# The bias table of a decoder block: one transfer from a padded row in place of two through DRAM, and its place in GpSimd's queue

## The chip, the cores and the metric

One NeuronCore of a Trainium2 chip runs the whole program. The metric is the device time of one execution in microseconds. The kernel is written in Bass, with every engine's program and every semaphore wait by hand.

## The reference

A decoder block on `x` (256 tokens x 1024), float32:

```
h = rmsnorm(x, mix_norm);  z = h @ w_in              # pool, q, k, v, indexer q/k/w, two gates
y_pool = pool_mixer(z_pool, pool_w, pool_scale) @ w_branch_pool      # trailing means over 2, 4, 8, 16 tokens
score  = sum_h wi * relu(qi . ki); each query keeps its top 64 causal keys
logits = q . k / 8 + table[rel_bucket(t - s)]        # T5 relative bias: a 32 x 8 table, 8 heads
y_attn = softmax(logits over the kept keys) @ v @ w_branch_attn
x = x + (sigmoid(gate0) * y_pool + sigmoid(gate1) * y_attn) @ w_out
x = x + moe(rmsnorm(x, ffn_norm))                    # 32 experts, top 4, clamped SwiGLU, w1 1024x2048, w2 1024x1024
out = rmsnorm(x, final_norm)
```

The bias depends on the distance t - s and the head alone. So for each head there is one row of values over distance, and the 128 x 256 tile of a block of queries is that row shifted by one element from partition to partition.

## The kernel before

**The first part (to about 180 us).** The weights of all the projections come in 52 pieces of 512 KB or less, two to a slot of a ring of seven slots (`ring`), loaded by SP (`load`, L326), which waits for a slot's former pieces to be used up (`low_ready`). Each piece is split into a high part `wh` by ACT (`high`, L490) and a low part `wl` by DVE (`low`, L702), and PE makes three matmuls of each product (`three`, L1024 to L1026). Each engine's order is written out by hand in a loop over pieces n = 0 to 51, with the other work hung in at fixed n: `indexer_scores`, the top-k steps (`take_quarter`), `pooling` after piece 21 and `mixing` after piece 23 on PE, `softmax_in` on DVE from n = 23, `group_out(4)` on ACT at n = 27. ACT and DVE run at most four pieces ahead of PE (`LOOK`, `piece_used`).

**What the change touches.** PE multiplies the bias table by a one-hot matrix of buckets (L1199, at n = 1), and DVE copies the result of 8 heads x 256 distances to `skew`, partitions 0 to 7 (L831). GpSimd (POOL) then sends it through DRAM: to one row of 2048 floats (`row_dram`, L413), from there to 128 equal rows (`skew_dram`, L415), and back to SBUF as `bias` with a row step one short of a row, so that partition p starts p elements earlier (L418). DVE adds `bias` to the logits from `softmax_in(0)` on, which waits for `bias_loaded` and for both masks (`keepm_ready`). The place of `skew` in SBUF is later taken by `gates`, so ACT's `group_out(4)` waits until `skew` is saved. GpSimd's queue also carries `band` (the twelve 128 x 128 matrices of the trailing means, wanted by `pooling`, L1113 to L1115), `poolw` and `pscale` (wanted by `mixing`, L1123), four masks (`causal`, L424), and small loads for the router. It executes in order: a wait in its program holds everything behind it.

**The experts (from about 190 us).** Each expert needs 12 chunks of 1 MB. SP loads 384 of them into 21 places, later 16 (L350), each after a count that says that the place's former contents are used: counts of the first part for the first 21, `chunks_used` of PE afterwards. PE multiplies up (L1289), transposes, and multiplies down (L1331).

Of the kernel before, what the change touches and what calls it, by code (L numbers as in the profile page):

```python
# [69 lines left out]

K_ID, K_TRI, K_ONE, K_IOTA, K_FOLD, K_BAND = 0, 128, 256, 384, 448, 488
N_CONST = K_BAND + 12 * 128

R_MASK, R_COMB, R_COUNT = 5, 9, 11


def hybrid_block(nc, x, mix_cols, w_in, pool_w, pool_scale, w_bp, w_ba, rel_bias, w_out,
# [7 lines left out]
    with ctx:  # L85
        def sem(name):
            return ctx.enter_context(nc.semaphore(name))
# [99 lines left out]
        ring = new("ring", FRING * SLOT).rearrange("p (r n) -> p r n", r=FRING)  # L187
        o_gates = top[0]
        gates = new("gates", TB * 2 * D).rearrange("p (i b c) -> p i b c", i=2, b=TB)
        skew = at("skew", o_gates, SEQ)[0:NH, :]  # L190
        o_split = top[0]
        wh = new("wh", LOOK * PIECE, f32r).rearrange("p (i n) -> p i n", i=LOOK)
        wl = new("wl", LOOK * PIECE, f32r).rearrange("p (i n) -> p i n", i=LOOK)
# [12 lines left out]
        YSUM = bank[4:8]  # L206


        row_dram = nc.dram_tensor("row_dram", (1, NH * SEQ), f32, kind="Internal").ap()

        skew_dram = nc.dram_tensor("skew_dram", (P, NH * SEQ), f32, kind="Internal").ap()


        ring_loaded = [sem(f"ring_loaded{i}") for i in range(FRING)]
# [7 lines left out]
        router_loaded, b1_loaded, b2_loaded = sem("router_loaded"), sem("b1_loaded"), sem("b2_loaded")  # L222
        warm_ready = sem("warm_ready")
        skew_done, skew_ready = sem("skew_done"), sem("skew_ready")
        row_saved, skew_saved, bias_loaded = sem("row_saved"), sem("skew_saved"), sem("bias_loaded")
        squares_ready, var_ready, std_ready = sem("squares_ready"), sem("var_ready"), sem("std_ready")
        rstd_ready, h_ready = sem("rstd_ready"), sem("h_ready")
        tp_done, tp_high, tp_low, tp_evac = sem("tp_done"), sem("tp_high"), sem("tp_low"), sem("tp_evac")
# [174 lines left out]
        @block.gpsimd  # L403
        def _(pool):

            nc.gpsimd.memset(warm, 1.0).then_inc(warm_ready, 1)

            pool.dma_start(band, consts[:, K_BAND:].rearrange("p (m t) -> p m t", t=P)).then_inc(band_loaded, 16)
            pool.dma_start(poolw, pool_w.rearrange("g c d -> c g d")).then_inc(poolw_loaded, 16)
            pool.dma_start(pscale, pool_scale).then_inc(poolw_loaded, 16)  # L410

            pool.wait_ge(skew_ready, 1)
            pool.dma_start(row_dram.rearrange("o (h s) -> (o h) s", h=NH), skew).then_inc(row_saved, 16)  # L413
            pool.wait_ge(row_saved, 16)
            pool.dma_start(skew_dram, row_dram.to_broadcast([P, NH * SEQ])).then_inc(skew_saved, 16)  # L415
            pool.wait_ge(skew_saved, 16)
            skewed = bass.AP(tensor=skew_dram.tensor, offset=P - 1, ap=[[NH * SEQ - 1, P], [SEQ, NH], [1, SEQ]])
            pool.dma_start(bias, skewed).then_inc(bias_loaded, 16)  # L418

            def causal(ready, t, b, fill, done):  # L420

                n = P * (b + 1)
                pool.wait_ge(ready, b + 1)
                nc.gpsimd.affine_select(out=t[:, b, 0:n], in_=t[:, b, 0:n], compare_op=ALU.is_ge, fill=fill,  # L424
                                        base=P * b, pattern=[[-1, n]], channel_multiplier=1).then_inc(done, 1)


            for b in range(TB):
                causal(score_ready, score, b, MASKED, causal_ready)
            causal(kept_ready, keepm, 0, NEG_BIG, keepm_ready)  # L430


            pool.dma_start(gffn, ffn_norm.partition_broadcast(P)).then_inc(gffn_loaded, 16)
            pool.dma_start(wr, w_router.rearrange("(k p) e -> p k e", p=P)).then_inc(router_loaded, 16)
            pool.dma_start(br, b_router.partition_broadcast(P)).then_inc(router_loaded, 16)
            pool.dma_start(gcol, ffn_cols).then_inc(router_loaded, 16)
            causal(kept_ready, keepm, 1, NEG_BIG, keepm_ready)

            for n, q in enumerate(ORDER):
                half = slice(HALF * (q % 2), HALF * (q % 2 + 1))  # L440
                m = hs[:, q // 2, half]
                pool.wait_ge(gated, 4 + n + 1)
                nc.gpsimd.tensor_tensor(m, m, gates[:, 1, q // 2, half], ALU.add).then_inc(merged, 1)

            pool.wait_ge(piece_used, P_WO)
            pool.dma_start(b1s, b1).then_inc(b1_loaded, 16)
            pool.dma_start(b2s, b2).then_inc(b2_loaded, 16)

            pool.wait_ge(chunks_used, gain_free)
            pool.dma_start(gfin, final_norm.partition_broadcast(P)).then_inc(gfin_loaded, 16)  # L450
# [3 lines left out]
        def _(a):  # L454
# [80 lines left out]
            def group_out(g):  # L535

                a.wait_ge(piece_used, P_Q + 4 * (g + 1))
                for b in range(2):
                    src = bank[2 * (g % 2) + b][:, :]
                    pair = src.rearrange("p (b t) -> p b t", b=2)  # L540
                    if g < 2:
                        nc.scalar.activation((qT if g == 0 else kT)[:, 2 * b:2 * b + 2, :], pair, ACT.Copy)\
                            .then_inc(half_evac, 1)
                    elif g < 4:
                        nc.scalar.activation((vv if g == 2 else uu)[:, b, :], src, ACT.Copy).then_inc(half_evac, 1)
                    else:
                        if g == 4:
                            a.wait_ge(row_saved, 16)
                        nc.scalar.activation(gates[:, (g - 4) // 2, b, HALF * (g % 2):HALF * (g % 2 + 1)], src, ACT.Copy)\
                            .then_inc(half_evac, 1)  # L550

# [128 lines left out]
        def _(v):  # L680
# [144 lines left out]
            for n in range(N_PIECES):  # L825
                low(n)
                if n == 1:
                    normed_low()
                elif n == 3:
                    v.wait_ge(skew_done, 1)  # L830
                    nc.vector.tensor_copy(skew, bank[6][0:NH, 0:SEQ]).then_inc(skew_ready, 1)  # L831
                elif n == P_Q + 4:
                    scores()
                elif P_K < n <= P_K + 8:
                    take_quarter((n - P_K - 1) // 4, n % 4 == 0)
                elif n == 27:
                    mixed_low()
                elif n == 49:
                    merged_low((2, 3))

                q, p = n % 4, n // 4
                if 23 <= n < 37:
                    if q == 3:
                        softmax_in(2 * (p - 5))
                    elif q == 0:
                        softmax_in(2 * (p - 6) + 1)
                if 25 <= n < 39 and q in (1, 2):
                    softmax_out(2 * (p - 6) + q - 1)
                if 30 <= n < 43 and q == 2:
                    attended_low(p - 7)  # L850
                if n == 43:
                    for i in range(4):
                        gate_quarter(0, i)
                    for i in range(2):
                        gate_quarter(1, i)
                elif n == 45:
                    merged_low((0, 1))
                    for i in (2, 3):
                        gate_quarter(1, i)
# [564 lines left out]
```

## Time and profile before

| | us |
|---|---|
| median of 3 runs (1139.8 to 1141.71) | 1140.6 |
| the profiled execution | 1140.6 |
| its span | 1138.8 |
| PE busy in the span | 1073.6 (94%) |
| PE weight loads | 471.7 (41%) |
| DVE, ACT, GpSimd busy | 263.3, 200.2, 18.0 |

TensorE's granted clock is given as tenths of full speed, and in the windows as a fraction. The DMA share is the mean busy share of 16 DMA engines; it can come out a little above 1. A timeline row gives start, length (of a merged group from its first start to its last end), engine, line, operation, and in brackets the idle time before it with what ended it. A DMA issue on SP, POOL or ACT is a row of the engine that issues; the time until its data has landed is in the table of DMA issues. The ends of matmuls are modelled: their starts are the better clock.

### The profile page before, as it was taken

Reading aid. Unit: us, or ns where it says so; the run is one execution under the profiler, and the core shown is the slowest. Engines: PE = TensorE matmul, PEld = TensorE weight load, DVE = VectorE, ACT = ScalarE, POOL = GpSimd, SP = SyncE. Lnnn points to the kernel's source line nnn. Section 1 sums busy time; section 2 is a strip of 40 time slices with the busy share of each in tenths; the row PEclk is TensorE's granted clock in tenths of the full one; section 3 lists DMA queues with packets and bytes.
Section 4 is the critical chain, followed back from the end, with each engine's and each line's share of the span. In section 5 each row is a group of like instructions: output and inputs, shape, how many; then the busy total and the mean of one; then the engine's idle time right before and its main releaser. Section 6 shows DMA issues by size and latency. Waiting matters only on the chain.

```text
span 1138.8 us, 13512 instructions
## 1 busy us (share of the span) xinstructions
PE 1073.6 (94%) x5148; PEld 471.7 (41%) x5148; DVE 263.3 (23%) x595; ACT 200.2 (18%) x343; POOL 18.0 (2%) x26
## 2 busy tenths in 40 slices
PE   5999999999999999999999998989898989998996
PEld 5987786333333333333333333333232323233332
DVE  4866574111111111111111111111111111011112
ACT  5556643100100010001000100010000100010002
POOL 1200020000000000000000000000000000000000
PEclk9999999999999999999999999999999999999999
DMA  9954789999999999999999999999999999999995
GB/s 347 335 189 143 263 313 354 364 365 378 416 416 416 415 416 417 418 417 418 418 417 417 417 416 417 416 418 416 418 416 418 415 417 418 417 417 418 417 418 208
DMA packets 85741, 436.94 MB, mean 384 GB/s; under 512 B 7128, under 2 KB 8336, under 8 KB 52688
## 3 DMA queue, kind: packets, MB, share of 16 engines
q1 hardware_dynamic: 84320, 431.55, 94.3%
q0 software_dynamic: 1104, 4.75, 1.1%
q8 instruction: 18, 0.29, 0.1%
q10 hardware_dynamic: 288, 0.25, 0.1%
q14 instruction: 11, 0.09, 0.0%
HBM read 435.47 MB, written 2.11 MB: 384 GB/s over the span
## 4 chain that ended last, share of the span: by engine, by line
PE 53%; SPq 22%; DMA 19%; DVE 3%; issue 2%; ACT 1%; DVEq 0%; ACTq 0%
SPq L350 22%; PE bank L1289 21%; DMA place<-in_w 18%; PE bank L1331 10%; PE bank L1024 4%; PE bank L1025 4%; PE bank L1026 4%; PE bank L1217 3%; PE bank L1340 2%; PE bank L1260 1%; DMA ring<-in_w_in 1%; PE bank L1313 1%; DVE r L977 1%; DVE r L973 1%; DVE r L971 1%
## 5 line engine op out<-in xcount | busy, mean ns | idle before, releaser
L1289 PE MATMUL bank<-place,r 128*64 128x512 f32 x2048 | 456.0, 596 | 22.0 <-DMA place<-in_w 20.9
L1289 PEld LDWEIGHTS bank<-place,r 128*64 128x64 f32 x2048 | 139.9, 137 | 333.9 <-issue 266.2
L1331 PE MATMUL bank<-place,r 128*64 128x512 f32 x1024 | 226.8, 595 | 0.0
L970 DVE TENSOR_SCALAR r<-bank 128x512 f32<-128x512 f32 x32 | 22.1, 692 | 505.6 <-PE bank L1289 505.6
L1331 PEld LDWEIGHTS bank<-place,r 128*64 128x64 f32 x1024 | 70.8, 137 | 153.8 <-issue 153.8
L654 ACT ACTIVATE r<-r 128x512 f32<-128x512 f32 x32 | 20.2, 633 | 547.8 <-DVE r L970 547.8
L982 DVE COPY gffn<-bank 64x512 f32<-64x512 f32 x32 | 22.2, 694 | 277.7 <-PE bank L1331 277.7
L702 DVE TENSOR_TENSOR wl<-ring,wh 128x1024 fp32r<-128x1024 f32 (+1 forms) x52 | 64.2, 1244 | 46.3 <-ACT wh L490 45.7
L1217 PE MATMUL bank<-r 32*64 32x512 f32 x264 | 70.9, 613 | 0.0
L1260 PEld LDWEIGHTS bank<-r,hs 128*128 128x128 f32 x544 | 63.4, 192 | 14.4 <-issue 13.7
L1260 PE MATMUL bank<-r,hs 128*128 128x128 f32 x544 | 68.1, 278 | 0.0
L490 ACT ACTIVATE wh<-ring 128x1024 fp32r<-128x1024 f32 (+1 forms) x52 | 54.0, 1046 | 68.1 <-PE bank L1026 65.4
L666 ACT ACTIVATE gffn<-bank 64x512 f32<-64x512 f32 x32 | 18.9, 591 | 237.7 <-PE bank L1331 237.7
L1340 PE MATMUL bank<-gffn,r 128*128 128x512 f32 x128 | 59.2, 605 | 0.0
L1024 PE MATMUL bank<-wh,hTh 128*128 128x512 f32 x128 | 51.6, 403 | 0.4 <-DVE hTl L721 0.4
L1025 PE MATMUL bank<-wl,hTh 128*128 128x512 f32 x128 | 50.0, 391 | 0.0
L1026 PE MATMUL bank<-wh,hTl 128*128 128x512 f32 x128 | 50.0, 390 | 0.0
L1313 PE MATMUL bank<-cst,r 128*128 128x128 f32 x128 | 20.9, 286 | 23.6 <-DVE r L977 23.6
L1340 PEld LDWEIGHTS bank<-gffn,r 128*128 128x128 f32 x128 | 23.0, 189 | 35.9 <-issue 23.0
L1024 PE MATMUL bank<-hTh,wh 128*128 128x256 f32 x88 | 26.2, 297 | 2.4 <-DVE hTl L711 2.4
L1024 PEld LDWEIGHTS bank<-wh,hTh 128*128 128x128 f32 x128 | 24.0, 188 | 7.2 <-issue 1.5
L640 ACT ACTIVATE r<-bank 128x512 f32<-128x512 f32 x34 | 20.3, 598 | 34.9 <-PE bank L1260 34.9
(176 smaller groups left out, 595.4 us busy)
## 6 DMA issues: line engine op xcount, KB each, us to landing
place<-in_w SPq DMA_DIRECT2D x384, 1024.0 KB, 20.9
ring<-in_w_in SPq DMA_DIRECT2D x16, 1024.0 KB, 13.2
ring<-in_w_out SPq DMA_DIRECT2D x4, 1024.0 KB, 5.0
ring<-in_w_branch_pool SPq DMA_DIRECT2D x2, 1024.0 KB, 5.1
ring<-in_w_branch_attn SPq DMA_DIRECT2D x2, 1024.0 KB, 4.9
ring<-in_w_in SPq DMA_DIRECT2D x2, 768.0 KB, 10.4
xs<-in_x SPq DMA_DIRECT2D x2, 512.0 KB, 5.4
skew_dram<-row_dram POOLq DMA_DIRECT2D x1, 1024.0 KB, 8.0
```

Source lines behind the costliest of these rows:

```text
L350: sp.dma_start(dst, src).then_inc(loaded, 16)
L490: nc.scalar.activation(piece_cols(wh[:, n % LOOK, :], n), ring_piece(n), ACT.Copy).then_inc(high_ready, 1)
L702: nc.vector.tensor_tensor(piece_cols(wl[:, n % LOOK, :], n), ring_piece(n), piece_cols(wh[:, n % LOOK, :], n).bitcast(f32), ALU.subtract)\
L1024: mm(o, ah, bh, start=start and first_in_bank, stop=False, skip_group_check=True)
L1025: mm(o, ah, bl, start=False, stop=False, skip_group_check=True)
L1026: return mm(o, al, bh, start=False, stop=stop, skip_group_check=True)
L1217: mm(bk[part, :], sel[rows, :], b1s[rows, :], start=True, stop=False)
L1260: ins = mm(GATHER[:, k * P:(k + 1) * P], hs[:, b, d], pick[:, b, :], start=b == 0, stop=b == TB - 1)
L1289: ins = mm(bk[part, :], xgT[i // 2 % 2][:, k, own], w[:, c1:c1 + HALF], start=False, stop=k == KD - 1)
L1313: ins = nc.tensor.transpose(GA[:, c * P:(c + 1) * P], act[:, c * P:(c + 1) * P], ident)
L1331: ins = mm(YT[part, :], a_k, w[:, kk, c1:c1 + HALF], start=k == 0, stop=k == KD - 1)
L1340: mm(YSUM[2 * b + c][:, :], gT[:, b * P:(b + 1) * P], ys[:, c, :], start=False, stop=True, skip_group_check=True).then_inc(scattered, 1)
```

## The change

`row_dram` goes. `skew` gets 384 columns in place of 256, the last 128 set to zero by GpSimd, and is written in one DMA from its eight partitions, each repeated 128 times, to a `skew_dram` of 128 rows of 8 x 384 floats. The load of `bias` then takes 8 runs of 256 floats per partition in place of one run of 2048. In GpSimd's program this, `band`, `poolw` and `pscale` move behind three of the masks, and the write waits for twelve pieces to be used. `group_out(4)` waits for the write.

```diff
--- before.py
+++ after.py
@@ -70,6 +70,7 @@
 
 K_ID, K_TRI, K_ONE, K_IOTA, K_FOLD, K_BAND = 0, 128, 256, 384, 448, 488
 N_CONST = K_BAND + 12 * 128
+SKEW = 384
 
 R_MASK, R_COMB, R_COUNT = 5, 9, 11
 
@@ -187,7 +188,7 @@
         ring = new("ring", FRING * SLOT).rearrange("p (r n) -> p r n", r=FRING)
         o_gates = top[0]
         gates = new("gates", TB * 2 * D).rearrange("p (i b c) -> p i b c", i=2, b=TB)
-        skew = at("skew", o_gates, SEQ)[0:NH, :]
+        skew = at("skew", o_gates, SKEW)[0:NH, :]
         o_split = top[0]
         wh = new("wh", LOOK * PIECE, f32r).rearrange("p (i n) -> p i n", i=LOOK)
         wl = new("wl", LOOK * PIECE, f32r).rearrange("p (i n) -> p i n", i=LOOK)
@@ -206,9 +207,7 @@
         YSUM = bank[4:8]
 
 
-        row_dram = nc.dram_tensor("row_dram", (1, NH * SEQ), f32, kind="Internal").ap()
-
-        skew_dram = nc.dram_tensor("skew_dram", (P, NH * SEQ), f32, kind="Internal").ap()
+        skew_dram = nc.dram_tensor("skew_dram", (P, NH * SKEW), f32, kind="Internal").ap()
 
 
         ring_loaded = [sem(f"ring_loaded{i}") for i in range(FRING)]
@@ -222,7 +221,7 @@
         router_loaded, b1_loaded, b2_loaded = sem("router_loaded"), sem("b1_loaded"), sem("b2_loaded")
         warm_ready = sem("warm_ready")
         skew_done, skew_ready = sem("skew_done"), sem("skew_ready")
-        row_saved, skew_saved, bias_loaded = sem("row_saved"), sem("skew_saved"), sem("bias_loaded")
+        skew_saved, bias_loaded = sem("skew_saved"), sem("bias_loaded")
         squares_ready, var_ready, std_ready = sem("squares_ready"), sem("var_ready"), sem("std_ready")
         rstd_ready, h_ready = sem("rstd_ready"), sem("h_ready")
         tp_done, tp_high, tp_low, tp_evac = sem("tp_done"), sem("tp_high"), sem("tp_low"), sem("tp_evac")
@@ -404,18 +403,7 @@
         def _(pool):
 
             nc.gpsimd.memset(warm, 1.0).then_inc(warm_ready, 1)
-
-            pool.dma_start(band, consts[:, K_BAND:].rearrange("p (m t) -> p m t", t=P)).then_inc(band_loaded, 16)
-            pool.dma_start(poolw, pool_w.rearrange("g c d -> c g d")).then_inc(poolw_loaded, 16)
-            pool.dma_start(pscale, pool_scale).then_inc(poolw_loaded, 16)
-
-            pool.wait_ge(skew_ready, 1)
-            pool.dma_start(row_dram.rearrange("o (h s) -> (o h) s", h=NH), skew).then_inc(row_saved, 16)
-            pool.wait_ge(row_saved, 16)
-            pool.dma_start(skew_dram, row_dram.to_broadcast([P, NH * SEQ])).then_inc(skew_saved, 16)
-            pool.wait_ge(skew_saved, 16)
-            skewed = bass.AP(tensor=skew_dram.tensor, offset=P - 1, ap=[[NH * SEQ - 1, P], [SEQ, NH], [1, SEQ]])
-            pool.dma_start(bias, skewed).then_inc(bias_loaded, 16)
+            nc.gpsimd.memset(skew[:, SEQ:SKEW], 0.0).then_inc(warm_ready, 1)
 
             def causal(ready, t, b, fill, done):
 
@@ -430,6 +418,17 @@
             causal(kept_ready, keepm, 0, NEG_BIG, keepm_ready)
 
 
+            pool.wait_ge(piece_used, P_POOL - 4)
+            pool.wait_ge(skew_ready, 1)
+            pool.wait_ge(warm_ready, 2)
+            pool.dma_start(skew_dram.rearrange("p (h s) -> h p s", h=NH),
+                           skew.unsqueeze(1).to_broadcast([NH, P, SKEW])).then_inc(skew_saved, 16)
+            pool.wait_ge(skew_saved, 16)
+            skewed = bass.AP(tensor=skew_dram.tensor, offset=P - 1, ap=[[NH * SKEW - 1, P], [SKEW, NH], [1, SEQ]])
+            pool.dma_start(bias, skewed).then_inc(bias_loaded, 16)
+            pool.dma_start(band, consts[:, K_BAND:].rearrange("p (m t) -> p m t", t=P)).then_inc(band_loaded, 16)
+            pool.dma_start(poolw, pool_w.rearrange("g c d -> c g d")).then_inc(poolw_loaded, 16)
+            pool.dma_start(pscale, pool_scale).then_inc(poolw_loaded, 16)
             pool.dma_start(gffn, ffn_norm.partition_broadcast(P)).then_inc(gffn_loaded, 16)
             pool.dma_start(wr, w_router.rearrange("(k p) e -> p k e", p=P)).then_inc(router_loaded, 16)
             pool.dma_start(br, b_router.partition_broadcast(P)).then_inc(router_loaded, 16)
@@ -545,7 +544,7 @@
                         nc.scalar.activation((vv if g == 2 else uu)[:, b, :], src, ACT.Copy).then_inc(half_evac, 1)
                     else:
                         if g == 4:
-                            a.wait_ge(row_saved, 16)
+                            a.wait_ge(skew_saved, 16)
                         nc.scalar.activation(gates[:, (g - 4) // 2, b, HALF * (g % 2):HALF * (g % 2 + 1)], src, ACT.Copy)\
                             .then_inc(half_evac, 1)
 
@@ -828,7 +827,7 @@
                     normed_low()
                 elif n == 3:
                     v.wait_ge(skew_done, 1)
-                    nc.vector.tensor_copy(skew, bank[6][0:NH, 0:SEQ]).then_inc(skew_ready, 1)
+                    nc.vector.tensor_copy(skew[:, 0:SEQ], bank[6][0:NH, 0:SEQ]).then_inc(skew_ready, 1)
                 elif n == P_Q + 4:
                     scores()
                 elif P_K < n <= P_K + 8:
```

GpSimd's program before, from its first memset to the loads of the router (`r_67` is `band`, `r_64` the scores; AFFINE_SELECT is a mask):

```order
6 L406 MEMSET stat 128x2
7 L408 DMA r_67<-in_consts 128x1536
8 L409 DMA poolw<-in_pool_w 128x4x128
9 L410 DMA pscale<-in_pool_scale 128x4
10 L413 DMA row_dram<-skew 8x256
11 L415 DMA skew_dram<-row_dram 128x2048
12 L418 DMA bias<-skew_dram 128x2048
14 L424 AFFINE_SELECT r_64<-r_64 128x128
15 L424 AFFINE_SELECT r_64<-r_64 128x256
16 L424 AFFINE_SELECT keepm<-keepm 128x128
17 L433 DMA gffn<-in_ffn_norm 128x1024
21 L424 AFFINE_SELECT keepm<-keepm 128x256
```

The same stretch of GpSimd's program in the changed kernel:

```order
7 L406 MEMSET skew 8x128
9 L412 AFFINE_SELECT r_64<-r_64 128x128
10 L412 AFFINE_SELECT r_64<-r_64 128x256
11 L412 AFFINE_SELECT keepm<-keepm 128x128
12 L424 DMA skew_dram<-skew 8x128x384
13 L428 DMA bias<-skew_dram 128x8x256
14 L429 DMA r_67<-in_consts 128x1536
15 L430 DMA poolw<-in_pool_w 128x4x128
16 L431 DMA pscale<-in_pool_scale 128x4
17 L432 DMA gffn<-in_ffn_norm 128x1024
18 L433 DMA wr<-in_w_router 128x8x32
21 L412 AFFINE_SELECT keepm<-keepm 128x256
```

The three loads that stood first now stand behind the bias transfers and three masks, and the last mask stands behind all of them. On the other engines no instruction changes its place.

## Rows read from the trace of the kernel before

**Rows 1.** The chain that ended last, in order of time: start, us, what.

```profile
1.67 10.24 DMA ring<-in_w_in
...
665.91 25.14 DMA place<-in_w
...
726.26 25.13 DMA place<-in_w
```

**Rows 2.** Windows: length, five engines' busy time (x instructions), PEclk, DMA share, GB/s.

```profile
20.00:40.00 20.00, 19.97 (x166) 18.81 (x166) 12.20 (x22) 10.61 (x16) 3.13 (x5) 1.00 1.04 393
...
80.00:100.00 20.00, 20.00 (x108) 16.47 (x106) 13.46 (x40) 13.22 (x32) 0.00 (x0) 1.00 0.36 120
...
600.00:800.00 200.00, 189.34 (x888) 68.52 (x886) 29.20 (x66) 20.61 (x34) 0.00 (x0) 1.00 1.02 417
```

**Rows 3.** Timeline of the first 16 us: start, us, engine, line.

```profile
1.29 0.68 POOL L408 DMA_DIRECT2D r<-in_consts  x1 [0.44 <-issue]
...
9.13 0.20 ACT L478 ACTIVATE stat<-stat 128x1 f32<-128x1 f32 x1 [0.35 <-DVE stat L684]
...
11.93 1.58 ACT L490 ACTIVATE wh<-ring 128x768 fp32r<-128x768 f32 x2 [2.60 <-DMA ring<-in_w_in]
...
15.57 0.55 PE L1024 MATMUL bank<-hTh,wh 128*128 128x256 f32 x1 [2.38 <-DVE hTl L711]
```

**Rows 4.** Windows before and in the slow spacing.

```profile
7.50:12.00 4.50, 2.71 (x12) 2.34 (x13) 1.85 (x4) 1.55 (x6) 0.00 (x0) 1.00 1.05 342
...
15.50:19.70 4.20, 4.13 (x19) 4.16 (x20) 4.01 (x8) 2.40 (x5) 0.00 (x0) 1.00 1.05 387
19.70:25.00 5.30, 5.30 (x42) 4.74 (x41) 2.43 (x3) 2.15 (x3) 0.54 (x1) 1.00 1.04 387
```

**Rows 5.** DMA issues: KB each, median us from issue to landing.

```profile
ring<-in_w_branch_attn SPq DMA_DIRECT2D x2, 1024.0 KB, 4.9
...
skew_dram<-row_dram POOLq DMA_DIRECT2D x1, 1024.0 KB, 8.0
bias<-skew_dram POOLq DMA_DIRECT2D x1, 1024.0 KB, 7.7
...
r<-in_consts POOLq DMA_DIRECT2D x1, 768.0 KB, 7.7
...
poolw<-in_pool_w POOLq DMA_DIRECT2D x1, 256.0 KB, 8.0
r<-in_b POOLq DMA_DIRECT2D x1, 256.0 KB, 5.9
...
r<-in_b POOLq DMA_DIRECT2D x1, 128.0 KB, 7.0
...
row_dram<-skew POOLq DMA_DIRECT2D x1, 8.0 KB, 4.7
```

**Rows 6.** Timeline of GpSimd, 25 to 50 us.

```profile
28.26 0.57 POOL L415 DMA_DIRECT2D skew_dram<-row_dram  x1 [4.45 <-DMA row_dram<-skew]
36.52 0.54 POOL L418 DMA_DIRECT2D bias<-skew_dram  x1 [7.69 <-DMA skew_dram<-row_dram]
...
48.09 1.15 POOL L424 TENSOR_SCALAR_AFFINE_SELECT keepm<-keepm 128x128 f32<-128x128 f32 x1 [9.46 <-DVE keepm L757]
```

**Rows 7.** Timeline of ACT: the sixteenth `wh`.

```profile
52.18 1.06 ACT L490 ACTIVATE wh<-ring 128x1024 fp32r<-128x1024 f32 x1 [1.81 <-PE bank L1026]
```

**Rows 8.** Timeline of PE: pooling, piece 24, first transposes of probabilities.

```profile
80.24 0.38 PE L1113 MATMUL bank<-r 128*128 128x128 f32 x2
...
91.04 0.50 PE L1024 MATMUL bank<-wh,hTh 128*128 128x512 f32 x1
...
93.90 0.49 PE L1150 MATMUL bank<-cst,r 128*128 128x128 f32 x3
```

**Rows 9.** Timeline of DVE: the first softmax.

```profile
76.20 0.62 DVE L778 SCALAR_TENSOR_TENSOR r<-bank,bias 128x128 f32<-128x128 f32 x2
...
83.45 0.55 DVE L798 TENSOR_SCALAR r<-r,stat 128x128 f32<-128x128 f32 x2
```

## The prediction

> **What bounds the kernel now.** I read the chain of waits first, then the windows, then the timelines of the first 100 us engine by engine. From about 20 us on, PE has work in nearly every microsecond of the first part, while the DMA engines have room: their share falls from 1.04 in 20 to 40 us to 0.36 in 80 to 100 us [rows 2]. The chain starts with one transfer, the first slot of the weight ring, which holds it until 11.9 us [rows 1]. Only after that does PE begin its first piece, at 15.57 us [rows 3]. In the experts the weight transfers lead the chain: two experts take 726.26 - 665.91 = 60.4 us [rows 1], which is their 24 chunks of 1.049 MB at the 417 GB/s of that stretch [rows 2]. That late part is transfer bound, but the reader should see what starts its transfers: every slot of it is waited for by SP on a count that PE, DVE or ACT gives (`logit_read`, `low_ready`, `piece_used`, `chunks_used`). So if PE stands still for S us at 80 us, all these counts and all the transfers behind them come S later, and the end is S later; what is won at the start moves the end likewise. I take both in full.
>
> The profiled execution took 1140.6 us, 1138.8 of span and 1.8 around it; the median of the runs is the same 1140.6, so sums go against 1140.6.
>
> **Part 1: three loads leave the start.** `band` (768 KB) was issued at 1.29 us and landed 7.7 us later, at 9.0; `poolw` (256 KB), issued right behind it, took 8.0: both were in ahead of the first ring slot at 11.9 [rows 3, 5]. They are 1.05 MB; at the 342 GB/s of 7.5 to 12 us [rows 4] this is 3.1 us of all engines' time, so the slot would land at 8.8. ACT however is not free before 9.33 (the square root at 9.13 and its 0.20), so its first `wh` starts at about 9.4 in place of 11.93: 2.5 us. The transposes that `hTh` needs may hold back a little of it. I count 2.4. Further, 19 matmuls of the first piece start in the 4.2 us up to 19.7, 0.22 us apart, and 42 in the 5.3 us after, 0.126 apart, at a granted clock of 1.00 in both stretches [rows 4]; the slow spacing costs 4.2 - 19 x 0.126 = 1.8 us. PE would now go from the transposes into piece 0 with hardly a pause, which may end the slow spacing earlier; I count 0.6 for it. Together -3.0, bounds 0 (the slot is late for another reason) and -4.1.
>
> The added `memset` of 8x128 on POOL stands ahead of a wait of POOL for the scores; like the narrower copy target it costs nothing, and if it did cost, it would delay only POOL, which then waits anyway.
>
> **Part 2: the bias table goes through DRAM later and from eight partitions.** Before, three transfers in a row: 8 KB to `row_dram` (4.7 us), 1 MB from DRAM to DRAM (8.0), 1 MB back (7.7); the table lay in SBUF at 36.52 + 7.7 = 44.2, and DVE first read it at 76.20 [rows 5, 6, 9]. That chain was wholly hidden and its removal gives nothing. Now POOL first does its masks, waits for `piece_used` of 12, and issues the rest. Twelve pieces are done when ACT starts its sixteenth `wh`, at 52.18 [rows 7]; POOL's mask before that ends at 49.24 [rows 6]. So the write is issued at 52.2.
>
> It moves 128 x 8 rows of 384 floats, 1.573 MB, and all of it is read from partitions 0 to 7. No row of the trace has a large transfer from few partitions. Bounds by the nearest rows: at the 417 GB/s of an ordinary load over 128 partitions and 16 engines [rows 2] it takes 3.8 us; on 8 engines, one per row of the source, 7.5 us. If a partition gives no more than its part of such a load, 8/128 of 417 GB/s, 26 GB/s, one engine's share, it takes 60 us. I take two engines' share, 52.1 GB/s, 30.2 us: the ends are far apart, and the nearest row, half of the partitions (`b2s`, an `r<-in_b` of 128 KB into 64, 7.0 us) against all (`b1s`, one of 256 KB into 128, 5.9 us), has the narrower one slower [rows 5], which leans to the slow side. That row is weak, since the second was queued behind the first; the choice is mine, and both ends stay in the range.
>
> The Trainium skill, "SBUF — State Buffer", section "Door 1: The DMA port swizzle", says that transfer rate depends on how many of 16 ports the partitions reach, with 27.6 GB/s measured for partitions 0 to 3 and 104 for 0 to 15. Partitions 0 to 7 reach two ports, by its figures about 54 GB/s, an estimate of 29 us, with which the sum below would be 1.2 us lower; no row here tests it.
>
> The fixed part lies between 4.7 us (the 8 KB write under a full DMA) and 4.9 - 2.5 = 2.4 us (a 1 MB ring load of `w_branch_attn` at 417 GB/s) [rows 5]; I take 3.5. The write has landed at 52.2 + 30.2 + 3.5 = 85.9.
>
> Behind it on POOL, in order: `bias` at 86.2 (0.26 us from landing to issue, as 28.26 + 8.0 = 36.26 to 36.52), then `band` 0.6 us later, the length of such an issue [rows 6]. `bias` and `band` together are 1.84 MB, 4.4 us at 417 GB/s, with 2.4 fixed, 6.8 after the issue of `bias`; by their own rows `band` would need 7.7 from its own issue. I take 6.5 from its issue: landed at 93.3. `bias` lands by 93 and the second mask, now behind eight issues, is done at about 93 too.
>
> Who waits: PE runs the pooling of piece 21 at 80.24 [rows 8] and needs `band`: 93.3 - 80.24 = 13.1 us of standing still. DVE wants `bias` at 76.20 and gets it 17 us later, but its first softmax was done at 84.0 and PE wanted it at 93.90 [rows 8, 9], ten us of cover that moves along with PE's wait; `low(24)` behind it is wanted at 91.04 + 13.1 [rows 8]. `poolw` is wanted two pieces after `band` and lands within 2 us of it. The ring slots issued after 52 us carry pieces 28 and later, which PE wants after piece 24, so after 91.04 [rows 8]; about 40 us of cover against slower ring loads. ACT's wait on `skew_saved` stands at its piece 27, which it can begin only when PE is done with piece 23, at about 91, later than 85.9. After thirteen idle us PE should again go through the slow spacing of its start: I take its 1.8, bounds 0 and 2.5.
>
> Sum: 1140.6 + 13.1 + 1.8 - 3.0 = 1152.5 us.
>
> **Rivals.**
>
> A, the forecast: the write is bound by its eight source rows at one and a half to two and a half engines' share, 24 to 40 us, PE waits 7 to 23 us: 1146 to 1162, likeliest 1152.5.
>
> B, the write is fast enough. PE does not wait if write, fixed part included, takes under 33.7 - 13.1 = 20.6 us. On 8 or 16 engines it takes 7.5 or 3.8 plus 3.5 to 4.7: `band` lands by about 72 us, nothing waits, and part 1 alone is left: 1137.6. For it: the DMA share falls after 40 us [rows 2], and 1 MB from 8 KB of DRAM took only 8.0 [rows 5]. Against: that source was in DRAM. The Trainium skill, "DMA: Bandwidth & Descriptors", section "Rules for kernel authors", has a slowest dimension of 8 confine a transfer to at most 8 engines; the 16 engines' case would then be out, at no change of the time, and no row here shows it.
>
> C, one engine's share: 60 + 3.5 us, PE waits 43.2: 1140.6 + 43.2 + 1.8 - 3.0 = 1182.6.
>
> D, in between: the write takes 20 to 25 us, a wait of 0 to 5 eats the gain: 1138 to 1144. The sign turns at a write of about 22 us.
>
> E, that part 1 does not do what it says: with the loads gone the first slot still lands near 11.9, since the engines stay full of the ring loads that SP issues behind it. Then A is 1155.5 and B 1140.6. Against: loads issued after it can't be ahead of it in its own queue, and `band` and `poolw` landed ahead of it.
>
> **Numbers.** A 0.62, B 0.24, C 0.07, D 0.07 (E is inside each, one in seven). A measurement of this kernel tells 0.2%, 2.3 us, from no change. Slower: A and C and a third of D, 0.71. Faster: three quarters of B and a little of D, 0.19. Within 0.2%: the rest, 0.10. The range must reach into B: 1137.0 to 1162; the forecast's own is 1146 to 1162.
>
> **What would show it.** In the profile after: the write's time to landing on POOL (34 us; under 20 is B, over 60 C); a wait of PE before the pooling line put down to the `band` load, about 13 us, near 77 us on the new clock; matmuls at the slow spacing right behind it; DVE waiting for `bias` at its first softmax; the first `wh` on ACT at 9.4 and PE's first piece at 12.5 to 13.2. The pooling's start against that of PE's first piece, beside 80.24 - 15.57 of before, gives the wait without the start's gain, and two late experts should keep their 60.4 us. If the experts' part is shorter than before by what PE lost, the rule that all shifts in full is wrong.

## The result and the profile after

The changed kernel takes 1158.6 us (median of 4 runs, 1157.99 to 1158.87) against 1140.2 before in the same session: a ratio of 1.0158, 95% interval 1.0146 to 1.0171, or 18.4 us slower. The forecast was 1152.5, inside 1137 to 1162, slower. The span of the profiled execution went from 1138.8 to 1157.1 us.

The changed kernel's GpSimd, as a timeline (start, us, engine, line, and in brackets the idle time before with what ended it); these rows answer to [rows 3] and [rows 6]:

```profile
44.88 1.15 POOL L412 TENSOR_SCALAR_AFFINE_SELECT keepm<-keepm 128x128 f32<-128x128 f32 x1 [9.80 <-DVE keepm L756]
49.18 1.27 POOL L424 DMA_DIRECT2D skew_dram<-skew  x1 [3.15 <-PE bank L1025]
85.03 0.92 POOL L428 DMA_DIRECT2D bias<-skew_dram  x1 [34.58 <-DMA skew_dram<-skew]
85.94 0.56 POOL L429 DMA_DIRECT2D r<-in_consts  x1
```

The same kernel's table of DMA issues (KB each, us from issue to landing), beside [rows 5]:

```profile
skew_dram<-skew POOLq DMA_DIRECT2D x1, 1536.0 KB, 35.5
bias<-skew_dram POOLq DMA_DIRECT2D x1, 1024.0 KB, 9.2
...
r<-in_consts POOLq DMA_DIRECT2D x1, 768.0 KB, 11.0
```

PE, ACT and DVE of the changed kernel, from their timelines, beside [rows 3, 8, 9]:

```profile
9.31 1.58 ACT L489 ACTIVATE wh<-ring 128x768 fp32r<-128x768 f32 x2 [0.20 <-DMA ring<-in_w_in]
...
12.95 0.55 PE L1023 MATMUL bank<-hTh,wh 128*128 128x256 f32 x1
...
97.03 0.77 PE L1112 MATMUL bank<-r 128*128 128x128 f32 x2 [19.85 <-issue]
...
101.71 0.48 PE L1023 MATMUL bank<-wh,hTh 128*128 128x512 f32 x1
...
94.33 0.62 DVE L777 SCALAR_TENSOR_TENSOR r<-bank,bias 128x128 f32<-128x128 f32 x2 [21.26 <-DMA bias<-skew_dram]
```

The reader should see one chain. The write is issued at 49.18 and lands 35.5 us later; behind it on GpSimd stand `bias` and `band`; `band` is issued at 85.94 and lands 11.0 us later, at 96.9; and PE, which has nothing more to do from 77.2 on, starts the pooling at 97.03. The wait is booked as "issue", since the trace names no engine for it, but the landing of `band` ends 0.1 us before it. DVE stands 21.3 us for `bias` at the same time. From there on to 140 us PE has no other wait in this timeline.

Windows of the changed kernel (length, PE, PEld, DVE, ACT, POOL busy, granted clock as a fraction, DMA share, GB/s), while PE runs out of work, while it stands, and after:

```profile
49.00:85.00 36.00, 28.18 (x128) 22.54 (x126) 16.35 (x28) 14.77 (x17) 1.27 (x1) 0.94 0.66 121
85.00:97.00 12.00, 0.00 (x0) 0.00 (x0) 2.60 (x9) 1.13 (x5) 5.66 (x9) 0.50 1.03 375
77.00:80.00 3.00, 0.18 (x1) 0.00 (x0) 0.00 (x0) 0.00 (x0) 0.00 (x0) 1.00 0.53 70
82.00:97.00 15.00, 0.00 (x0) 0.00 (x0) 2.60 (x9) 1.13 (x5) 5.66 (x9) 0.50 0.96 330
97.00:101.00 4.00, 3.96 (x18) 4.00 (x19) 3.06 (x11) 1.41 (x2) 0.00 (x0) 0.50 0.73 222
102.00:104.00 2.00, 2.00 (x10) 1.63 (x9) 0.00 (x0) 1.46 (x5) 0.00 (x0) 1.00 0.99 397
```

The piece that follows the pooling, in the timeline of the kernel before, and one window of 30 us, first in the kernel before and then in the kernel of a later experiment that has the same slow write and keeps PE busy through the window (`band` is early there):

```profile
82.83 0.48 PE L1024 MATMUL bank<-wh,hTh 128*128 128x512 f32 x1
```

```profile
54.00:84.00 30.00, 30.00 (x149) 24.86 (x148) 20.64 (x42) 16.31 (x25) 1.25 (x1) 1.00 0.60 193
54.00:84.00 30.00, 30.00 (x149) 24.87 (x148) 15.07 (x24) 13.41 (x16) 0.00 (x0) 1.00 0.65 110
```

Three things stand in them. With PE idle the granted clock fell to 0.50, that is 1.2 GHz of 2.4, and PE did most of the pooling's 24 matmuls at that level: 101.71 - 97.03 = 4.7 us, where the kernel before took 2.6 (the pooling begins at 80.24 [rows 8], and its next piece at 82.83). While the slow write ran, all the DMA engines together moved 121 GB/s, the ring loads among it; that the ring had more to load is seen from the last two lines, 110 GB/s with the write in it where the kernel before moves 193. And as soon as the write had landed, they went to 375 GB/s: held-back ring loads, `bias`, `band` and the router's loads all at once.

**The balance.** The start gained 3.2 us (the sixteenth `wh` of ACT, by which the write is released, starts at 48.97 against 52.18 [rows 7]). PE's wait cost 19.9 and the slow clock 2.1. That is +18.8. The first chunk of an expert is issued at 146.44 against 127.56, +18.9, and the span is 18.3 longer. ACT and SP of the changed kernel, then SP of the kernel before:

```profile
48.97 1.06 ACT L489 ACTIVATE wh<-ring 128x1024 fp32r<-128x1024 f32 x1 [1.82 <-PE bank L1025]
...
146.44 978.92 SPq L349 DMA_DIRECT2D place<-in_w  x384
```

```profile
127.56 978.81 SPq L350 DMA_DIRECT2D place<-in_w  x384
```

The last 0.6 us came back at the very end: the last chunk in the chain took 25.18 us against 25.57 before, and the rest lies in the tail behind it; no run looked for the reason.

### The profile page after: what moved, and what is told of

Read it like the earlier page. It is cut to its first block, busy times and chain, and to the rows that moved or that the text cites. A ratio compares the mean times of both kernels' runs of the same rounds, so it can differ in the third digit from the quotient of the medians.

```text
span 1157.1 us, 13513 instructions
## 1 busy us (share of the span) xinstructions
PE 1075.3 (93%) x5148; PEld 473.0 (41%) x5148; DVE 262.9 (23%) x595; ACT 199.9 (17%) x343; POOL 17.7 (2%) x26
## 4 chain that ended last, share of the span: by engine, by line
PE 52%; SPq 22%; DMA 18%; issue 4%; DVE 3%; ACT 1%; DVEq 0%; ACTq 0%
SPq L349 21%; PE bank L1288 20%; DMA place<-in_w 17%; PE bank L1330 10%; PE bank L1023 4%; PE bank L1024 4%; PE bank L1025 4%; PE bank L1216 3%; PE bank L1339 2%; PE bank L1259 1%; PE bank L1312 1%; DVE r L972 1%; DVE r L976 1%; DVE r L970 1%; PE bank L1013 1%
## 5 line engine op out<-in xcount | busy, mean ns | idle before, releaser
L1288 PE MATMUL bank<-place,r 128*64 128x512 f32 x2048 | 456.1, 596 | 21.6 <-DMA place<-in_w 20.5
L665 ACT ACTIVATE gffn<-bank 64x512 f32<-64x512 f32 x32 | 18.9, 589 | 237.8 <-PE bank L1330 237.8
L1023 PE MATMUL bank<-wh,hTh 128*128 128x512 f32 x128 | 51.6, 403 | 0.4 <-DVE hTl L720 0.4
L1025 PEld LDWEIGHTS bank<-wh,hTl 128*128 128x128 f32 x128 | 24.0, 188 | 5.2
## 6 DMA issues: line engine op xcount, KB each, us to landing
ring<-in_w_branch_pool SPq DMA_DIRECT2D x2, 1024.0 KB, 13.8
skew_dram<-skew POOLq DMA_DIRECT2D x1, 1536.0 KB, 35.5
```

The costliest lines, as they stand in the source:

```text
L1023: mm(o, ah, bh, start=start and first_in_bank, stop=False, skip_group_check=True)
L1025: return mm(o, al, bh, start=False, stop=stop, skip_group_check=True)
L1288: ins = mm(bk[part, :], xgT[i // 2 % 2][:, k, own], w[:, c1:c1 + HALF], start=False, stop=k == KD - 1)
```

## Experiments

Nine kernels ran. The source of the write comes first, since all else hangs on it.

### Eight, sixteen, 128 partitions as source

The row of bias values is made in more partitions: PE gets the table with its columns repeated, so that partition 8r + h holds head h, and each partition writes 128 / copies rows. Parts of the diff against the changed kernel (for two copies only `COPIES` differs):

```diff
+COPIES = 16
...
+            pool.wait_ge(table_loaded, 32)
+            nc.gpsimd.tensor_copy(table_w.rearrange("p (r h) -> p r h", h=NH),
+                                  table.unsqueeze(1).to_broadcast([BUCKETS, COPIES, NH])).then_inc(wide_ready, 1)
...
-            pool.dma_start(skew_dram.rearrange("p (h s) -> h p s", h=NH),
-                           skew.unsqueeze(1).to_broadcast([NH, P, SKEW])).then_inc(skew_saved, 16)
+            rows = bass.AP(tensor=skew_dram.tensor, offset=0,
+                           ap=[[SKEW, COPIES * NH], [COPIES * NH * SKEW, P // COPIES], [1, SKEW]])
+            pool.dma_start(rows, skew.unsqueeze(1).to_broadcast([COPIES * NH, P // COPIES, SKEW])).then_inc(skew_saved, 16)
...
-                    mm(bank[6][0:NH, 0:SEQ], table, hot, start=True, stop=True).then_inc(skew_done, 1)
+                    pe.wait_ge(wide_ready, 1)
+                    mm(bank[6][0:COPIES * NH, 0:SEQ], table_w, hot, start=True, stop=True).then_inc(skew_done, 1)
...
```

> The changed kernel, with the bias rows in 128 partitions in place of 8 (PE gets the table with its 8 columns repeated 16 times), so that the write of 1.573 MB is read from all partitions, each row written 8 times. Theory (the write is slow because its source is eight partitions): it lands in 8 to 10 us in place of 35.5, bias and band are in long before piece 21, PE does not wait, and only the gain of the start is left: about 1137.2. Rival (the write is slow by its 1024 runs of 1536 B, or by where they land in DRAM): 30 us or more again and a time near 1158.

Measured: 1136.98 us, ratio to before 0.9972 (0.9960 to 0.9983). The write of the kernel with sixteen copies, in its table of DMA issues:

```profile
skew_dram<-skew POOLq DMA_DIRECT2D x1, 1536.0 KB, 7.2
bias<-skew_dram POOLq DMA_DIRECT2D x1, 1024.0 KB, 7.2
r<-in_consts POOLq DMA_DIRECT2D x1, 768.0 KB, 9.1
```

The same bytes, in the same runs of 1536 B, to the same places in DRAM: 7.2 in place of 35.5 us. The rival falls; it is the source side of the transfer that was slow. (The outer dimension of the write grew from 8 to 128 with it; the kernels with rows apart, below, hold it at 8.) PE has no wait at the pooling, and the start's gain is left.

> The same with the rows in 16 partitions (two copies). Theory (the rate goes with the group of partitions that the source reaches): half the time of the data, 15 to 18 us and about 20 with the fixed part, so it lands near 69 and band near 78, PE waits 0 to 3 us: 1137 to 1141. Rival (only the number of DMA engines counts, 8 before and 16 now, and the source can't hold them back): 8 to 10 us as with 128 partitions.

Measured: 1141.34 us, ratio 1.0010 (1.0000 to 1.0019), 0.3 us above the expected range. The write took 18.3 us, half of 35.5. That is not yet enough: `band` landed 11.3 us after its issue at 68.20, at 79.5. The two-copy kernel's PE and its windows before, in and after the wait:

```profile
79.62 0.46 PE L1118 MATMUL bank<-r 128*128 128x128 f32 x2 [2.96 <-issue]
```

```profile
74.00:76.50 2.50, 2.50 (x12) 1.88 (x10) 0.00 (x0) 2.34 (x2) 0.00 (x0) 1.00 1.03 368
76.50:79.50 3.00, 0.16 (x1) 0.00 (x0) 2.45 (x8) 0.98 (x5) 0.00 (x0) 1.00 1.03 386
79.50:82.00 2.50, 2.38 (x13) 2.41 (x14) 2.43 (x9) 0.95 (x2) 0.00 (x0) 0.61 1.05 370
82.00:84.00 2.00, 2.00 (x14) 2.00 (x13) 0.78 (x4) 0.60 (x1) 0.00 (x0) 0.63 1.05 257
84.00:88.00 4.00, 4.00 (x20) 3.31 (x19) 0.00 (x0) 2.46 (x6) 0.00 (x0) 1.00 1.04 402
```

The wait of 3 us was followed by a stretch at a lower clock (0.61), and the two together ate the gain of the start.

### Eight partitions, four and eight apart

Two copies changed the number of partitions and, perhaps, of DMA engines at once. Here the source is again eight rows and the outer dimension of the write 8, only their distance differs: in partitions 0, 4, 8 to 28, and in 0, 8, 16 to 56. The table's columns are repeated for PE as above, so that the rows come out where they are wanted. Of the edit only the write is shown; for eight apart it has 8 in place of the two 4.

```diff
-            pool.dma_start(skew_dram.rearrange("p (h s) -> h p s", h=NH),
-                           skew.unsqueeze(1).to_broadcast([NH, P, SKEW])).then_inc(skew_saved, 16)
+            pool.dma_start(skew_dram.rearrange("p (h s) -> h p s", h=NH),
+                           skew[0:4 * NH:4, :].unsqueeze(1).to_broadcast([NH, P, SKEW])).then_inc(skew_saved, 16)
```

> Again eight source rows and a slowest dimension of 8, but in partitions 0, 4, 8 to 28 in place of 0 to 7. Theory A (neighbouring partitions share a way out, four to one): each row now has its own, the data takes 7.5 us on 8 engines and the write lands after 11 to 13 us, time about 1137.2. Theory B (a single partition gives only so much, or eight engines do): 35 us as before and about 1158.6.

Measured: 1136.45 us, ratio 0.9964 (0.9951 to 0.9978). The write, in the table of DMA issues of the kernel with rows four apart:

```profile
skew_dram<-skew POOLq DMA_DIRECT2D x1, 1536.0 KB, 13.8
```

Eight partitions give the data in 13.8 us (11 to 13 were expected) if they don't stand side by side. So a single partition was not the limit at 35.5, nor was anything that goes with an outer dimension of 8.

> As with the rows four partitions apart (write landed in 13.8 us), now eight apart: partitions 0, 8, 16 to 56. Theory A (each row in a group of four of its own is enough): 13.8 us and about 1136.5 again. Theory B (partitions 32 apart share a way out, so that rows 0 and 32, 8 and 40, 16 and 48, 24 and 56 go in pairs over four ways): as with two copies in partitions 0 to 15, 18 to 19 us to landing, and 1138 to 1141.

Measured: 1142.25 us, ratio 1.0014 (1.0004 to 1.0024); a little above the range of theory B in time, for PE waited 3.4 us. The write, in the table of DMA issues of the kernel with rows eight apart:

```profile
skew_dram<-skew POOLq DMA_DIRECT2D x1, 1536.0 KB, 19.2
```

Farther apart, and slower: the eight rows no longer have a way each. The time is that of four ways, as theory B has it for partitions 32 apart; it gives the number of ways and not which rows are paired. With the five cases (four neighbours share a way, and those 32 on share it too) one picture fits: two ways 35.5, four ways 18.3 and 19.2, eight 13.8, sixteen 7.2 us. From the two cases with eight rows and 2 and 4 ways, 35.5 - 19.2 = 16.3 us = (1.573 MB / r) x (1/2 - 1/4), so r = 24.1 GB/s for a way, and the fixed part is 35.5 - 32.6 = 2.9 us. Two cases fix two unknowns; the others test them. Four ways from sixteen partitions: 19.2 by this, measured 18.3. Sixteen ways: 7.0, measured 7.2. Eight ways: 11.1, measured 13.8; what limits beside the ways there, no run looked for.

The Trainium skill, "SBUF — State Buffer", section "Door 1: The DMA port swizzle", puts partitions 0 to 3 and 32 to 35 on one port, 4 to 7 and 36 to 39 on another, 27.2 GB/s each. The runs agree with the number of ports that this map gives for each case, the pair at a distance of 32 included, and show 24.1 in place of 27.2 per port for a source beside ring loads.

### One part alone: the loads out of the start

This is the kernel before with one edit; the bias table still goes through `row_dram`.

```diff
-            pool.dma_start(band, ...)      # with poolw, pscale: ahead of the wait for skew_ready
...
             pool.dma_start(bias, skewed).then_inc(bias_loaded, 16)
+            pool.dma_start(band, consts[:, K_BAND:].rearrange("p (m t) -> p m t", t=P)).then_inc(band_loaded, 16)
+            pool.dma_start(poolw, pool_w.rearrange("g c d -> c g d")).then_inc(poolw_loaded, 16)
+            pool.dma_start(pscale, pool_scale).then_inc(poolw_loaded, 16)
```

> The kernel before with one part of the change alone: band, poolw and pscale are issued behind the load of bias and not at the start; the bias table goes through row_dram as before. Theory (the start's gain carries to the end in full): PE's first piece at about 12.9, band in by 45 us, no new wait, 1140.2 - 3.2 = 1137.0. Rival (the gain is given back in the experts, which transfers bound): 1139.5 to 1140.2.

Measured: 1135.85 us, ratio 0.9963 (0.9949 to 0.9976): the gain carries to the end in full, and at 4.4 us it is larger than the 3.2 that were expected. PE's first pieces in the timeline of this kernel, beside [rows 3]:

```profile
12.67 0.55 PE L1024 MATMUL bank<-hTh,wh 128*128 128x256 f32 x1
...
13.24 0.38 PE L1026 MATMUL bank<-hTh,wl 128*128 128x256 f32 x1
13.45 0.28 PE L1024 MATMUL bank<-hTh,wh 128*128 128x256 f32 x1
13.58 0.28 PE L1025 MATMUL bank<-hTl,wh 128*128 128x256 f32 x1
```

PE starts 2.9 us earlier (12.67 against 15.57), and its slow spacing ends here at 13.4 and not near 20. The first expert's chunk is issued at 123.11, 4.5 us earlier than before. In the changed kernel the spacing became dense only at 16.0, so its gain was 3.2. That is no property of its program: the kernel with `band` beside the slow write (below) has the same instructions up to that write, its spacing ended at 13.3, and its sixteenth `wh` on ACT starts at 47.63, 4.5 us earlier than before. PE of that kernel:

```profile
12.53 0.55 PE L1023 MATMUL bank<-hTh,wh 128*128 128x256 f32 x1
...
13.30 0.33 PE L1023 MATMUL bank<-hTh,wh 128*128 128x256 f32 x1
13.46 0.28 PE L1024 MATMUL bank<-hTl,wh 128*128 128x256 f32 x1
```

So with the same opening the gain of the start was 3.2 us in one profiled execution and 4.5 in another; what sets the end of the spacing stays open. This kernel, the one with the rows four apart and the one with sixteen copies all beat both kernels, and their intervals overlap. This one has nothing of the bias change in it: all that the others win is the place of the three loads, and one transfer in place of two through DRAM wins nothing that these runs could measure.

### The next wait behind `band`

```diff
             nc.gpsimd.memset(skew[:, SEQ:SKEW], 0.0).then_inc(warm_ready, 1)
+            pool.dma_start(band, ...)      # with poolw, pscale: back at the start
...
-            pool.dma_start(band, ...)      # with poolw, pscale: behind bias
```

> The changed kernel with band, poolw and pscale back at the start of GpSimd's program. The start's gain of 3.2 is gone and the write lies at 52.2 to 88. Theory (the next wait behind band's is bias): PE passes the pooling without a wait, DVE waits for bias until about 96 in place of 76.2, 20 us late against ten of cover, and PE waits 7 to 10 us for the low part of piece 24 and for the first softmax: 1148 to 1152. Rival (bias stays hidden, band alone was late): 1140.2.

Measured: 1157.16 us, ratio 1.0146 (1.0129 to 1.0163), outside what was expected. With `band` in at 9 us the change still costs 16.9 us. Beside the changed kernel, which has 18.4 and the start's gain of 3.2 in it, the early `band` has taken away about 18.4 + 3.2 - 16.9 = 4.7 us, of a wait of 19.9. PE, DVE and ACT of the kernel with the three loads back at the start, from their timelines:

```profile
102.48 3.75 PE L1122 MATMUL bank<-r,poolw 128*128 128x256 f32 x8 [13.52 <-ACT r L554]
...
98.38 0.62 DVE L777 SCALAR_TENSOR_TENSOR r<-bank,bias 128x128 f32<-128x128 f32 x2 [21.67 <-DMA bias<-skew_dram]
...
99.92 0.40 ACT L571 ACTIVATE r<-r,stat 128x128 f32<-128x128 f32 x1 [19.36 <-DVE stat L788]
...
101.76 1.05 ACT L554 ACTIVATE r<-bank 128x512 f32<-128x512 f32 x2
```

PE stood 13.5 us not at piece 24 but at the mixing (L1122), which needs `pooledT` from ACT (L554). That copy stands in ACT's program behind the first exponentials (L571), and these wait for DVE, which waits for `bias`. The next kernel tests this by moving one call of ACT, on top of the same order of loads:

```diff
-                elif n == 25:
+                elif n == 24:
                     pooled()               # ahead of exps(0) in place of behind it
```

> The kernel with the three loads at the start and the slow write (1157.2, PE stood 13.5 us ahead of the mixing, because ACT's pooled() stood behind its exponentials, which waited for DVE and so for bias), with pooled() now ahead of those exponentials on ACT. Theory: the mixing no longer waits, and PE's wait moves on to the low part of piece 24 and the first softmax, which DVE gives only after bias: 8 to 11 us, about 1152 to 1155. Rival (ACT's order is not the reason): 13 us ahead of the mixing again and 1157.

Measured: 1154.84 us, ratio 1.0133 (1.0116 to 1.0150), in the expected range of times; the wait stood at another place than expected. PE of the kernel with `pooled()` ahead:

```profile
101.36 0.80 PE L1136 MATMUL bank<-r 64*128 64x128 f32 x4 [10.93 <-DVE r L777]
...
108.93 0.52 PE L1149 MATMUL bank<-cst,r 128*128 128x128 f32 x3 [1.64 <-DVE mixl L762]
```

The mixing no longer waits. The wait moved on to the logits of the next pair of heads (L1136), whose banks DVE frees with the same softmax, 10.9 us. So ACT's order is the reason for the 13.5, and a third waiter stood right behind it. A `bias` for which DVE stands 21.7 us costs 14.3 to 16.9 us even with `band` in early.

### `band` beside the slow write

```diff
                            skew.unsqueeze(1).to_broadcast([NH, P, SKEW])).then_inc(skew_saved, 16)
+            pool.dma_start(band, ...)      # with poolw, pscale: ahead of the wait
             pool.wait_ge(skew_saved, 16)
...
-            pool.dma_start(band, ...)      # with poolw, pscale: behind bias
```

> The changed kernel with band, poolw and pscale issued right behind the slow write and ahead of the wait for it. The start's gain is kept. Theory: band comes in beside or behind the slow write, at the latest at 86 us, and bias, now with less beside it, at 92 to 94; what is left is DVE's wait for bias, as with the loads at the start, less 3.2: 1145 to 1149, and up to 1152 if band is held back to 86. Rival (bias hidden): 1137.2.

Measured: 1150.96 us, ratio 1.0092 (1.0075 to 1.0108), within the last of the expected ranges. The DMA issues of this kernel:

```profile
r<-in_consts POOLq DMA_DIRECT2D x1, 768.0 KB, 37.0
...
poolw<-in_pool_w POOLq DMA_DIRECT2D x1, 256.0 KB, 5.9
...
pscale<-in_pool_scale POOLq DMA_DIRECT2D x1, 2.0 KB, 37.1
```

`band`, issued at 49.12 right behind the slow write, took 37.0 us and landed at 86.1; PE began the pooling at 86.21 after 10.4 us of standing. `poolw`, issued after it, seems to slip by, but it doesn't: it shares one semaphore with `pscale`, and the table books the first sixteen of that semaphore's 32 updates to `poolw` and the others to `pscale`. The trace keeps the time of each update, sixteen to a transfer (us):

| kernel, transfer | issued | first half of the updates | second half |
|---|---|---|---|
| `band` beside the write: slow write | 47.85 | 51.6 to 52.1 | 82.7 to 83.3 |
| the same: `band` | 49.12 | 53.8 to 54.6 | 85.4 to 86.1 |
| the same: `poolw` and `pscale`, 32 updates | 49.67, 50.43 | 54.6 to 55.5 | 86.7 to 87.5 |
| eight rows four apart: write | 48.27 | 52.0 to 52.3 | 60.5 to 62.0 |
| two copies, sixteen partitions: write | 48.66 | 65.8 to 66.5 | 66.7 to 67.0 |

In the first three rows half of the updates came within 6 us of the issue, and the other half only at the end of the slow write and behind it. I read this as one update from each of the 16 DMA engines: the write from eight rows has its data on eight of them, and what is issued behind it in the same queue passes on the other eight and waits on these. With sixteen rows all sixteen updates come late together, so the data lies on all of them. That an update stands for an engine is an inference; the trace doesn't name the engine.

### The slow write early

```diff
             nc.gpsimd.memset(skew[:, SEQ:SKEW], 0.0).then_inc(warm_ready, 1)
+            # the write and its waits stand here, without the wait for piece_used;
+            # bias, band and the rest stay behind the masks
```

> The changed kernel with the slow write issued as soon as its row is there, about 20.5 us, ahead of the masks; bias and the other loads stay behind the masks. Theory (the slow write holds back the ring loads that share its engines, as the 60 to 160 GB/s of its stretch in the changed kernel say): it lands near 57 and nothing waits at piece 21, but the ring is not yet full at 20 us and the ring loads fall behind PE, which waits for them 2 to 12 us: 1139 to 1149. Rival (it takes only its own bandwidth): no wait, 1137.2.

Measured: 1138.49 us, ratio 0.9986 (0.9976 to 0.9996), half a us below the expected 1139 to 1149, and PE's wait below the expected 2 to 12. The write took 36.6 us, from 19.65 on, and no transfer was late at piece 21. The ring was: windows of this kernel during and after the write, and ACT's waits:

```profile
20.00:56.00 36.00, 35.98 (x273) 34.06 (x272) 27.03 (x63) 15.86 (x23) 3.62 (x4) 1.00 0.74 169
56.00:84.00 28.00, 26.98 (x133) 21.68 (x132) 17.12 (x34) 16.08 (x26) 6.50 (x9) 1.00 1.04 367
```

```profile
57.65 2.01 ACT L488 ACTIVATE wh<-ring 128x1024 fp32r<-128x1024 f32 x2 [7.08 <-DMA ring<-in_w_in]
...
74.83 2.01 ACT L488 ACTIVATE wh<-ring 128x1024 fp32r<-128x1024 f32 x2 [5.02 <-DMA ring<-in_w_in]
```

169 GB/s during the write against 367 behind it: the write moves only 43 GB/s itself and takes far more than that from the ring loads. ACT had to wait 17.3 us in all for ring loads, four times, and PE, up to four pieces behind, lost 1.0 us of it. The theory holds in kind, and its price was set too high; the cover of the pieces already split stood between the two.

## Why the prediction was right, and where its terms were off

The sum allowed a loss of 11.9 us, and 18.4 came. The path was the one forecast: a write bound by its source, `band` late behind it, PE standing at the pooling. Its terms, one by one:

**The start, -3.0, measured -3.2** (and -4.5 where only that was changed). The slot landed early enough for ACT to start at 9.31 (9.4 forecast), and PE began at 12.95 (12.5 to 13.2). Both its parts came so: PE began 2.6 us earlier, and 13 matmuls at the slow spacing in place of 19 are the other 0.6. This last part, 0.6 with a bound of 1.7, was the one that varied between runs.

**The write, 33.7 us, measured 35.5.** Two engines' share of an ordinary load, 52.1 GB/s, was chosen between ends of 26 and 417; the fit gives 48.2. The price was right for a reason that the rows before did not hold: two ways out of SBUF for partitions 0 to 7. As far as the rows go, a value picked between ends so far apart was lucky to come within 2 us. Rivals B and C fell with it.

**`band` from issue to landing, 6.5 us, measured 11.0: the mis-sized term.** With the issue of `bias`, which took 0.92 and not 0.6, and the longer write it makes 13.1 into 19.9. The 6.5 took the DMA engines to be nearly free at that time, as they were in the kernel before, a share of 0.36 in 80 to 100 us [rows 2]. They were full: 1.03 at 375 GB/s in 85 to 97 us, ring loads that the slow write had held back among it. The prediction counted the cover of the ring loads against PE, which held, and not what they would do to `bias` and `band`. The pile is not needed for the miss, though. The kernel with only the loads moved has no slow write, its DMA engines are busy with ordinary ring loads, and `band`, behind `bias` as well, took as long:

```profile
r<-in_consts POOLq DMA_DIRECT2D x1, 768.0 KB, 11.3
```

With `band` behind the 1 MB of `bias` in one queue, it took 9.1 to 11.7 us in all kernels, and 7.6 to 7.7 where it went first; the DMA engines were busy at a share near 1 each time. What the place in the queue and what the ring loads add, no run separates.

**The slow stretch behind the wait, 1.8, measured 2.1.** Forecast from the slow spacing of the start, where the granted clock reads 1.00; behind the wait it reads 0.50. The price is alike, the rows are not, and nothing here shows that it is one mechanism.

**`bias`, ten us of cover: the step that missed.** The prediction looked at who wants the first softmax on PE (93.90) and at piece 24, and not at what stands behind the waiting exponentials on ACT: `pooled()`, which PE wants at the mixing. With `band` early that costs 13.5 us, and with `pooled()` out of the way the logits behind DVE cost 10.9. In the changed kernel none of it was seen, because PE was standing for `band` at the same time. Whoever had repaired `band` alone would have won some 4.7 us of 21.6.

**All shifts in full:** 18.9 us at the first chunk, 18.3 at the end, and the late experts keep their pace, 745.16 - 684.79 = 60.4 us for two, as the chain of the changed kernel has it (60.4 before [rows 1]):

```profile
684.79 25.17 DMA place<-in_w
...
745.16 25.18 DMA place<-in_w
...
1107.41 25.18 DMA place<-in_w
```

## What to carry to other kernels

Ask of every DMA how many partitions it touches in SBUF and which, not only how many bytes it moves: the same 1.5 MB took 35.5, 18.3, 13.8 and 7.2 us. Setting the eight rows four partitions apart costs one small copy on GpSimd, and with it the loss of 1.6% is gone; what is left is the 0.4% that the place of the three loads wins. When a transfer becomes late, list what stands behind each waiting instruction on each in-order engine; two waits that overlap hide one another, and mending the visible one brings little. Loads that are wanted late belong behind those that the first matmul needs, if nothing slow stands ahead of them in the queue that issues them.

## What the runs showed of the hardware

- A write of 1.573 MB to DRAM took 35.5 us from partitions 0 to 7 (44 GB/s with its fixed part, 48 without it by the fit), 19.2 from eight partitions eight apart (82 GB/s), 18.3 from partitions 0 to 15, 13.8 from eight partitions four apart (114 GB/s), and 7.2 from all 128.
- A transfer issued behind the slow write in the same queue got half of its completion updates within 6 us and the other half only at the end of the write, 37 us after its issue.
- Such a write slows the others: all DMA engines together, the write included, moved 110 GB/s where the kernel before moves 193 in the same window (54 to 84 us), and 169 with the write early, against 367 behind it.
- The granted clock fell to 0.50 while PE stood for 19.9 us and to 0.61 in the window behind a wait of 3 us; at the start of the kernel the matmuls of the first piece come 0.21 us apart in place of 0.12 with the granted clock at 1.00, for 4.2 us in the kernel before and 0.8 in the one with only the loads moved.
